# Two chained transformer layers on one core: memory rows turned beside the gates, first gated head's decays first, head norms moved, values centred

### What does this kernel compute?

```python
aq = rms_norm(aq.reshape(bsz, s, A_HEADS, A_HEAD_DIM), a_q_g)      # 8 heads of 128, 256 tokens
ak = rms_norm(ak.reshape(bsz, s, A_HEADS, A_HEAD_DIM), a_k_g)
...
o = rwkv7_scan(rh, dh, kh, vh, -kk, kk * ah)                       # linear in vh; 16 heads of 64
mean = jnp.mean(o, axis=-1, keepdims=True)
var = jnp.mean(jnp.square(o - mean), axis=-1, keepdims=True)
o = ((o - mean) * lax.rsqrt(var + GN_EPS)).reshape(bsz, s, B_WIDTH) * f(ln_w) + f(ln_b)
bonus = jnp.sum(rh * kh * f(r_k), axis=-1, keepdims=True) * vh
...
m = rms_norm(mem, mem_norm_g)                                      # 256 rows x 2048
mk, mv = jnp.split(m @ w_mem_kv, 2, axis=-1)
...
log_a = jax.nn.log_sigmoid(z) / GLA_GATE_TAU                       # 4 heads of 128 keys
b = jnp.cumsum(chunked(log_a), axis=3)                             # within chunks of 64 tokens
q_in = qc * jnp.exp(b)
k_in = kc * jnp.exp(-b)
```

### Which lines change?

The memory rows are turned a quarter at a time ahead of the last gate units, one unit between quarters, into four buffers. Half of the high part goes into a new tensor, `mem_first`, which lies over a spent part of the arena, so that it needn't wait for the up-projection's operand. The gated layer's logarithms, sums and decays are made for head 0 first and for the other three heads after it. The head norms of `a_q` and `a_k` stand 6 units apart in place of 5. The RWKV values are transposed against `centre` (the identity less 1/64) in place of `eye`, so that the output has mean zero over each head; the matmul for the mean, its read-out and one wait chain go, and ScalarE squares the output straight from PSUM.

```diff
+            link(pool.tensor_scalar(centre[:], eye[:], -1.0 / 64, None, ALU.add))
...
-                fill(p - 1, "mean")
-                if p:
-                    deviation(p - 1)
                 fill(p - 1, "kk")
...
-            def deviation(p):
-                act.wait_ge(sem("dev_ready"), p + 1)
-                act.activation(r_dsq, r_dd, ACT.Square, scale=1.0 / 8).then_inc(sem("dev_sq"), 1)
...
                 act.wait_ge(sem("o_done"), p + 1)
-                act.activation(r_o, psB[:, 0:T], ACT.Copy).then_inc(sem("o_read"), 1)
+                act.activation(r_dsq, psB[:, 0:T], ACT.Square, scale=1.0 / 8)
+                act.activation(r_dd, psB[:, 0:T], ACT.Copy).then_inc(sem("o_read"), 1)
...
-                heads_norm(src, 128, hn_sq, hn_rs, fill, 5)
+                heads_norm(src, 128, hn_sq, hn_rs, fill, 6)
...
-            fill.drain()
+            fill(MEM_TURN_AT + 3 - 10)
+
+            def mem_high(q):
+                act.wait_ge(sem("turn_copied"), 8)
+                act.activation(mem_hi[q], mem_t[q], ACT.Copy).then_inc(sem("mem_hi"), 1)
+
+            mem_high(0)
+            mem_high(1)
+            fill.drain()
             act.wait_ge(sem("unit_used"), first[phases["mem"][0]])
-            for q in range(4):
-                act.wait_ge(sem("turn_copied"), 2 * q + 2)
-                act.activation(tiles4((y_hi, y_lo)[q // 2], q % 2), mem_t[q % 2], ACT.Copy).then_inc(sem("mem_hi"), 1)
+            mem_high(2)
+            mem_high(3)
...
-            act.activation(l_exp, l_exp, ACT.Exp, scale=-1.0).then_inc(sem("act_step"), 1)
-            fill(2)
-            seen.need("act_step")
-            act.activation(l_exp, l_exp, ACT.Ln, bias=1.0).then_inc(sem("gla_ln"), 1)
-            fill(4)
+
+            def logs(cols):
+                act.activation(l_exp[:, cols], l_exp[:, cols], ACT.Exp, scale=-1.0).then_inc(sem("act_step"), 1)
+                seen.need("act_step")
+                act.activation(l_exp[:, cols], l_exp[:, cols], ACT.Ln, bias=1.0).then_inc(sem("gla_ln"), 1)
+
+            logs(slice(0, T))
+            fill(1)
...
             act.wait_ge(sem("gla_cs"), 1)
             decays(0)
+            fill(2)
+            logs(slice(T, 4 * T))
+            fill(3)
+            act.wait_ge(sem("gla_cs"), 2)
...
-            def deviation(p):
-                dve.wait_ge(sem("mean_done"), p + 1)
-                dve.scalar_tensor_tensor(r_dd, psC[:, 0:T], -1.0 / 64, r_o, ALU.mult, ALU.add).then_inc(sem("dev_ready"), 1)
-                dve.wait_ge(sem("dev_ready"), p + 1)
...
-            fill(2)
+            fill(1)
             dve.wait_ge(sem("gla_min"), 1)
-            dve.wait_ge(sem("gla_ln"), 1)
-            link(dve.tensor_tensor(l_log, l_log, l_exp, ALU.subtract))
-            for c in range(16):
-                ins = dve.tensor_tensor_scan(l_cs[:, 64 * c:64 * c + 64], ones[:, 0:64], l_log[:, 64 * c:64 * c + 64],
-                                             0.0, ALU.mult, ALU.add)
-                if c == 3:
-                    ins.then_inc(sem("gla_cs"), 1)
-                    fill(1)
-            fill(3)
+
+            def sums(part, heads):
+                cols = slice(heads[0] * T, (heads[-1] + 1) * T)
+                dve.wait_ge(sem("gla_ln"), part + 1)
+                link(dve.tensor_tensor(l_log[:, cols], l_log[:, cols], l_exp[:, cols], ALU.subtract))
+                for c in range(4 * heads[0], 4 * heads[-1] + 4):
+                    ins = dve.tensor_tensor_scan(l_cs[:, 64 * c:64 * c + 64], ones[:, 0:64], l_log[:, 64 * c:64 * c + 64],
+                                                 0.0, ALU.mult, ALU.add)
+                ins.then_inc(sem("gla_cs"), 1)
+
+            sums(0, range(1))
+            fill(1)
...
             decayed(0)
+            fill(2)
+            sums(1, range(1, 4))
+            fill(2)
             for h in range(4):
                 fill(1)
                 dve.wait_ge(sem("gla_a"), h + 1)
...
-            def mean(p):
+            def variance(p):
                 pe.wait_ge(sem("o_read"), p + 1)
-                pe.matmul(psC[:, 0:T], blk[:], r_o, start=True, stop=True).then_inc(sem("mean_done"), 1)
...
-                            on_heads(psA[:, chunk(c)], (r_rkv[:, 2, chunk(c)], eye[:, :]))
+                            on_heads(psA[:, chunk(c)], (r_rkv[:, 2, chunk(c)], centre[:, :]))
...
-            turn(mem_tiles[:2])
-            fill(2)
-            turn(mem_tiles[2:4])
-            fill.drain()
-            turn(mem_tiles[4:])
+            for q in range(4):
+                if q:
+                    fill(1)
+                turn(mem_tiles[2 * q:2 * q + 2])
+            fill.drain()
             run(unit, "mem")
```

More of the change, by code:

```diff
@@ L185, in build @@
         eye = sb("eye", [P, CHUNK])
+        centre = sb("centre", [P, CHUNK])
         m_strict = sb("m_strict", [P, CHUNK], U8)
@@ L203, in build @@
             mem_lo = sb("mem_lo", [P, KD, T], F32R, mem_ctx)
+            mem_first = sb("mem_first", [P, KD // 2, T], F32R, mem_ctx)
         arena = sb("arena", [P, ARENA], F32, y_ctx)
@@ L213, in unit_size, with tiles4_of @@
             return k * tiles * P
+        def tiles4_of(v, j):
+            return v[:, 4 * j:4 * j + 4, :].rearrange("p a b -> p (a b)")
         def area(kb, *shape):
@@ L263, in build @@
         r_w, r_u, r_sf = (v.rearrange("p (a b) -> p a b", b=CHUNK) for v in (r_bt, r_kt, r_rs))
-        r_o, r_af, r_o2 = r_bt, r_d[:, 0, :], r_d[:, 1, :]
+        r_af, r_o2 = r_d[:, 0, :], r_d[:, 1, :]
         r_dd, r_dsq, r_var = (v[:, :, :].rearrange("p a b -> p (a b)") for v in (r_vt, r_btt, r_ktt))
@@ L276, in build @@
         mem_rows = [area(16, D), area(64, D)]
-        mem_t = [area(24, UNIT), area(28, UNIT)]
+        mem_t = [area(4 * q, UNIT) for q in range(4)]
+        mem_junk = [area(24, UNIT), area(28, UNIT)]
+        mem_hi = [tiles4_of(v, q) for v in (mem_first, y_hi) for q in range(2)]
         c_k, c_v = area(24, KB, T), area(64, 2, BW)
@@ L836, in _ @@
                     pair_begin(p + 1)
-            fill(KB - 1, "o")
-            deviation(KB - 1)
             fill(KB - 1, "mean")
@@ L861, in _ @@
                         act.wait_ge(sem("mem_sums"), q + 1)
-                    act.activation(mem_t[q], mem_rows[a][:, q * UNIT:(q + 1) * UNIT], ACT.Square, scale=D ** -0.5,
+                    act.activation(mem_junk[q], mem_rows[a][:, q * UNIT:(q + 1) * UNIT], ACT.Square, scale=D ** -0.5,
                                    accum_out=small[:, 20 + 2 * a + q:21 + 2 * a + q]).then_inc(sem("mem_sums"), 1)
@@ L1202, in pair_begin @@
                 fill(p - 1, "decays")
-            def deviation(p):
-                dve.wait_ge(sem("mean_done"), p + 1)
-                dve.scalar_tensor_tensor(r_dd, psC[:, 0:T], -1.0 / 64, r_o, ALU.mult, ALU.add).then_inc(sem("dev_ready"), 1)
-                dve.wait_ge(sem("dev_ready"), p + 1)
             def pair_end(p):
+                dve.wait_ge(sem("o_read"), p + 1)
                 inverse_root(r_var)
@@ L1301, in _ @@
             fill(2)
-            heads_norm(a_q, "a_q_g", 1, hn_rs, fill, 5)
-            heads_norm(a_k, "a_k_g", 1, hn_rs, fill, 5)
+            heads_norm(a_q, "a_q_g", 1, hn_rs, fill, 6)
+            heads_norm(a_k, "a_k_g", 1, hn_rs, fill, 6)
             fill.drain()
@@ L1324, in mem_low @@
                 seen.need("mem_hi")
-                h = (y_hi, y_lo)[q // 2][:, 4 * (q % 2):4 * (q % 2) + 4, :].rearrange("p a b -> p (a b)")
-                l = mem_lo[:, 4 * q:4 * q + 4, :].rearrange("p a b -> p (a b)")
-                dve.tensor_tensor(l, mem_t[q % 2], h.bitcast(F32), ALU.subtract).then_inc(sem("mem_lo"), 1)
+                dve.tensor_tensor(tiles4_of(mem_lo, q), mem_t[q], mem_hi[q].bitcast(F32), ALU.subtract).then_inc(sem("mem_lo"), 1)
             for q in range(4):
-                if q == 1:
-                    fill(2)
-                if q == 2:
-                    fill.drain()
-                if q >= 2:
-                    mem_low(q - 2)
-                    dve.wait_ge(sem("mem_lo"), q - 1)
+                if q:
+                    fill(1)
                 for g in range(2):
@@ L1340, in _ @@
                     for t in range(2):
-                        dst = mem_t[q % 2][:, g * 512 + t * T:g * 512 + (t + 1) * T]
+                        dst = mem_t[q][:, g * 512 + t * T:g * 512 + (t + 1) * T]
                         ins = dve.tensor_scalar(dst, src[:, t * T:(t + 1) * T], g1("mem_norm_g", 4 * q + 2 * g + t), None, ALU.mult)
                     ins.then_inc(sem("turn_copied"), 1)
+            mem_low(0)
+            mem_low(1)
+            fill.drain()
             mem_low(2)
@@ L1470, in _ @@
                         "f": (tiles_of(f_hi, KF), tiles_of(f_lo, KF)),
-                        "mem": (tiles_of(y_hi, KB) + tiles_of(y_lo, KB), tiles_of(mem_lo, KD))}
+                        "mem": ([v[:, t * T:(t + 1) * T] for v in mem_hi for t in range(4)], tiles_of(mem_lo, KD))}
             def unit(n, part=None):
```

(15 more changed lines are left out.)

### What does the profiler show before the change?

The page is one execution under the profiler, slowest core; times in us unless marked ns, Lnnn a source line. Parts: engine busy times, 40 slices in busy tenths (PEclk is TensorE's granted clock), DMA queues, the critical chain, the costliest instruction groups (busy, mean ns, idle before and its releaser), DMA issues.

```text
span 3058.3 us, 44494 instructions
## 1 busy us (share of the span) xinstructions
PE 3001.5 (98%) x19026; PEld 2566.8 (84%) x19026; DVE 1657.6 (54%) x2009; ACT 1341.5 (44%) x1556; POOL 73.4 (2%) x180
## 2 busy tenths in 40 slices
PE   7999999999999999999999999999999999999998
PEld 7998888878987988889988889888888888888886
DVE  5555555585665465554554456554555444444444
ACT  5344433454454444444444444444444444444333
POOL 4000000001000000000000000000000000000000
PEclk9999999999999999999999999999999999999999
DMA  6444444456565655656556646666556666666554
GB/s 194 117 119 117 119 118 125 123 154 196 171 205 165 187 164 172 187 159 186 172 170 188 180 130 162 195 189 186 193 182 183 182 189 179 186 187 198 187 189 147
DMA packets 355098, 516.32 MB, mean 169 GB/s; under 512 B 18224, under 2 KB 137156, under 8 KB 354132
## 3 DMA queue, kind: packets, MB, share of 16 engines
q1 hardware_dynamic: 354132, 510.27, 55.9%
q0 software_dynamic: 768, 3.20, 0.4%
HBM read 511.29 MB, written 2.11 MB: 168 GB/s over the span
## 4 chain that ended last, share of the span: by engine, by line
PE 93%; DVE 4%; ACT 1%; issue 1%; DMA 1%; SPq 0%; DVEq 0%; ACTq 0%
PE gp L1499 21%; PE gp L1500 21%; PE gp L1501 21%; PE gp L1508 8%; PE gp L1510 7%; PE gp L1509 7%; PE ps L1671 4%; DVE w_lo L969 1%; PE ps L1556 1%; PE ps L1628 1%; PE ps L1659 1%; PE ps L1613 1%; ACT w_hi L597 0%; DVE arena L963 0%; DMA w_raw<-in_w_in 0%
## 5 line engine op out<-in xcount | busy, mean ns | idle before, releaser
L969 DVE TENSOR_TENSOR w_lo<-w_raw,w_hi 128x1024 fp32r<-128x1024 f32 (+2 forms) x976 | 1168.2, 1202 | 1029.0 <-ACT w_hi L597 1025.8
L597 ACT ACTIVATE w_hi<-w_raw 128x1024 fp32r<-128x1024 f32 (+2 forms) x976 | 1010.4, 1040 | 1157.3 <-PE gp L1501 896.1
L1499 PE MATMUL gp<-w_hi,h_hi 128*128 128x512 f32 x1920 | 768.7, 400 | 0.5 <-DVE y_lo L1158 0.5
L1500 PE MATMUL gp<-w_hi,h_lo 128*128 128x512 f32 x1920 | 758.6, 395 | 0.0
L1501 PE MATMUL gp<-w_lo,h_hi 128*128 128x512 f32 x1920 | 758.4, 395 | 0.0
L1508 PE MATMUL gp<-h_hi,w_hi 128*128 128x256 f32 x2080 | 610.3, 293 | 5.1 <-DVE h_lo L1032 2.6
L1509 PE MATMUL gp<-h_lo,w_hi 128*128 128x256 f32 x2080 | 583.2, 280 | 0.0
L1510 PE MATMUL gp<-h_hi,w_lo 128*128 128x256 f32 x2080 | 583.2, 280 | 0.0
L1501 PEld LDWEIGHTS gp<-w_lo,h_hi 128*128 128x128 f32 x1920 | 360.5, 188 | 87.6
L1499 PEld LDWEIGHTS gp<-w_hi,h_hi 128*128 128x128 f32 x1920 | 360.5, 188 | 87.1 <-DVE y_lo L1158 0.7
L1500 PEld LDWEIGHTS gp<-w_hi,h_lo 128*128 128x128 f32 x1920 | 360.6, 188 | 84.2
(11 more groups left out here) (286 smaller groups left out, 1979.0 us busy)
## 6 DMA issues: line engine op xcount, KB each, us to landing
w_raw<-in_w_in SPq DMA_DIRECT2D x384, 512.0 KB, 3.7
w_raw<-in_w_ffn_gate SPq DMA_DIRECT2D x88, 512.0 KB, 4.4
w_raw<-in_w_ffn_up SPq DMA_DIRECT2D x88, 512.0 KB, 4.3
w_raw<-in_w_ffn_down SPq DMA_DIRECT2D x88, 512.0 KB, 4.1
w_raw<-in_w_in SPq DMA_DIRECT2D x136, 256.0 KB, 3.3
w_raw<-in_w_in SPq DMA_DIRECT2D x128, 192.0 KB, 3.1
w_raw<-in_w_mem_kv SPq DMA_DIRECT2D x32, 512.0 KB, 4.1
w_raw<-in_w_o SPq DMA_DIRECT2D x32, 512.0 KB, 4.0
```

Source lines behind the costliest of these rows:

```text
L597: act.activation(w_hi[:, slot, 0:size], w_raw[:, slot, 0:size], ACT.Copy).then_inc(sem("hi_done"), 1)
L969: dve.tensor_tensor(w_lo[:, slot, 0:size], w_raw[:, slot, 0:size], w_hi[:, slot, 0:size].bitcast(F32), ALU.subtract)\
L1499: pe.matmul(o, xh, wh, start=(k == 0), stop=False)
L1500: pe.matmul(o, xl, wh, start=False, stop=False)
```

### How long did it take before?

| what | before |
|---|---|
| time, median of 3 runs | 3059.59 us |
| the profiled execution's own time | 3060.0 us |
| its span in the trace | 3058.3 us |
| TensorE matmul busy | 3001.5 us, 98% of the span |
| VectorE busy | 1657.6 us, 54% |
| ScalarE busy | 1341.5 us, 44% |
| mean granted TensorE clock | 0.994 |

### What happened to the run time?

Change in run time: -0.31%.

The changed kernel took 3049.1 us (median of 8 runs, 3046.9 to 3051.03) against 3059.21 us before (8 runs beside it, 3054.01 to 3060.62): 10.1 us less by the medians, a ratio of 0.9969 with a 95% interval of 0.9958 to 0.998. The span of the profiled execution is 3045.1 us against 3058.3 us.

What follows compares the result with a forecast made beforehand. TensorE, busy 98% of the span, was taken to bound the kernel. The terms 3.5 + 1 + 5 + 3.5 - 3 gave 10 us faster: 3049.5 us, between 3043 and 3056.

Steps and rivals of the forecast that it cites:

- head norms: At the head norms, TensorE works 37.25 us of 40 at clock 0.96; 3.5 of 4.3 us come back.
- memory turn: At the turning of the memory rows, TensorE works 8.07 us of 12 at clock 0.86; 5 of 5.6 us come back.
- RWKV pairs: In the RWKV layer: mean matmuls removed save 3.5 us, a shorter chain of waits between pairs another 1 us.
- gated start: At the gated layer's start, making head 0's decays first loses about 3 us.
- The named reason: At the head norms: the third norm stands where ScalarE has just waited for a block's end; at 6 units apart none does.
- the shorter chain of waits: Between RWKV pairs: fewer chained waits should give another 1 us.
- the overlap: RWKV mean matmuls: 4.7 us busy, but their records overlap, so 3.5 us counted as removed from the path.
- The main reason given for it: In the gated layer's start: fewer splits run ahead; the three after the scans (2.01 us) were for units TensorE needs anyway.
- a pair: In the gated layer's start: ScalarE gets a second pair of table loads; the one ahead of the logarithm took 1.28 us.
- the later heads' twelve scans: In the gated layer's start: making head 0's decays first takes these scans (2.21 us) off head 0's chain.

### Why was the prediction right, and which of its terms were off?

The gain was forecast at 10 us and measured at 10.1 us. The forecast was a sum of gaps of TensorE, which is busy 98% of the span. **The main cause is the two gaps that were closed, with the clock drops behind them**: with the memory turn and the head norms changed and all else as before, the kernel took 3046.3 us against 3056.9 us, 10.6 us less. The other two parts of the change are small and partly cancel: in the traces the RWKV pairs gain 1.1 us and the gated start loses 2.1 us.

- **Memory turn (the memory rows transposed ahead of their projection), 5 us forecast: held.** TensorE had stopped for about 3.9 us, because the second half of the turned rows waited for buffers and for the rounding behind the last gate unit, and then worked 4.7 us at a mean clock of 0.64. Turned beside the gate units, the stretch has no idle time, a clock of 1.00, and 5.9 us less. Alone it brought 7.0 us (0.9977, 0.9967 to 0.9988).
- **Head norms, 3.5 us forecast: held, a little small in the trace.** The stretch lost 5.0 us; by the medians the norms brought 3.6 us beside the memory turn. The named reason, a norm placed where ScalarE has just waited for a block's end, is a little over half of it. With the old spacing of 5 units and a start one unit later, off every block end, 2.7 us came back in the stretch (2.2 us by the medians, 0.9985 to 1.0003); two waits of 0.7 us for VectorE's division remained, which are gone at 6 units.
- **RWKV pairs, 3.5 us for the mean matmuls and 1 us more for the shorter chain of waits: the step that failed.** The matmuls had the size forecast, but the overlap was wrong: time taken out ahead of a wait is not time off the path. Against the old pairs with as many falls of the clock, the busy time fell by 3.6 us (544.85 to 541.23), but TensorE's idle time grew by 2.5 us, and the stretch became 1.1 us shorter. What it waits for at a pair's boundary isn't the mean's chain but the next pair's scaled operands (3.7 us before, 5.2 us after) and squared keys (1.9 and 3.1 us); with less to do ahead of them it only comes sooner to the same wait. The shorter chain gave nothing back. With the centred values alone the kernel took 3057.5 us against 3056.9 us (1.0003, 0.9994 to 1.0012): of the 4.5 us at most 1.8 us came.
- **Gated start (the logarithms, sums and decays of the gated attention), a loss of 3 us forecast: held, but for one of its steps.** The stretch grew by 2.1 us. With this part alone the kernel took 4.7 and 3.5 us more in two comparisons (1.0014, 1.0005 to 1.0023, and 1.0008, 0.9998 to 1.0019). The main reason given for it holds: fewer splits of weights run ahead, and TensorE's waits for them grew from 1.6 to 3.4 us. ScalarE makes one more table load of 1.28 us in the stretch, not a pair. What failed is that the later heads' twelve scans would leave head 0's chain. The wait for head 0's decayed keys (3.1 us before) did go, but the scans and three splits still stand ahead of the copy of head 0's turned keys on VectorE, and TensorE now waits 3.5 us for that copy.

That the sum came out this close is partly luck: the pairs gave less and the two gaps more than forecast. By the lengths of the stretches in the traces the parts come to 5.9 + 5.0 + 1.1 - 2.1 = 9.9 us. By their medians they come to 10.6 less 4.1 us (mean of the two gated comparisons) less 0.6 us, some 6 us, where the whole change brought 10.1 us (interval 6 to 13 us). The medians are no finer than that: the kernel before alone had 3055.9, 3056.9 and 3059.2 us in three comparisons. The traces need no help of one part by another, but the times don't rule it out.

### What carries over to other kernels?

Where one engine is busy almost all of the time, price its stops one by one, gap and the slower clock behind it together, before counting work taken out: here 6.7 us of idle time were worth 10.6 us, and 3.6 us of removed matmul time about 1. Small work that needs a helper engine belongs some units away from the place where that engine reads out a finished block. Starting one chain sooner can be a loss when the same engines' splits of weights are pushed behind it.

### What did the runs show of the hardware?

The clock drop behind an unchanged stop isn't the same in every execution. At the norm that opens the second layer, the same code with the same wait of 4.4 us was followed by a mean clock of 0.65 in the kernel before (first fence) and of 0.85 in the changed one (second fence), in windows from the first turned rows to the third:

```profile
1331.21:1343.32 12.11, 11.35 (x66) 10.98 (x67) 7.87 (x9) 4.05 (x4) 0.00 (x0) 0.65 0.16 45
```

```profile
1317.33:1327.45 10.12, 9.12 (x66) 8.91 (x67) 7.77 (x9) 4.06 (x4) 0.00 (x0) 0.85 0.19 52
```

That is 2.0 us of the 13.2 us between the two profiled spans, in a place that the change doesn't touch; the medians, 10.1 us apart, are the better measure. With the memory turn alone, the unchanged gated start ran at a clock of 1.00 and took 33.9 us, where it took 35.4 to 36.1 us at 0.95 in the other kernels that leave it unchanged. And in the RWKV pairs, left as they were, the clock fell twice in three traces (552.8 to 553.0 us) and once in two (551.4 to 551.5 us, in one of them after taking off a unit of 2.8 us). The Trainium skill (TensorE: Matmul & The Clock Gate, Part 1) says that the number of slow matmuls at a kernel's start differs from run to run; these rows show such a difference in the middle of a kernel. Differences of one or two microseconds between single traces are within this.
